# A decoder layer on 8 cores: the state-space input products read u from a layout made through DRAM, and the sample tokens' part is cut into small steps

### What does this kernel compute?

```python
# one layer: FFN 1, mixer (attention beside a state-space block), FFN 2, final norm
y = macaron_half_ffn(y, *ffn1)
q, k, v, u = split_projection(rmsnorm(y, mix_norm), w_in)
attn = swa_prompt(q, k, v, rel_bias, sinks)          # swa_sample for the sample group
ssm, s_re, s_im = s5_block(u, x0, *ssm_w)
y = y + jnp.concatenate([attn, ssm], axis=-1) @ w_out
y = macaron_half_ffn(y, *ffn2)

# s5_block: 32 groups of 16 channels, each driving 64 complex states
bu = jnp.einsum('blgc,gpc->blgp', ug, b_bar)          # the input products
bu = bu.at[:, 0].add(lam_bar * x0)
_, xs = lax.associative_scan(combine, (a, bu), axis=1)
y = jnp.real(jnp.einsum('gcp,blgp->blgc', c_mat, xs)) + d_skip * uf
y = jax.nn.gelu(y); y = y * jax.nn.sigmoid(y @ w_glu + b_glu)
```

### What was edited?

The input products' weights, BzR, are written once to DRAM and read back in place as BzU, with four residues of 32 channels on the 128 partitions. For each half and channel tile, u is written from uS to DRAM (`u_out`) and read back into one buffer ux in the same layout (`u_in`, four loads, released by the `z` that read the buffer last; `us_in`, 16 loads for the sample tokens). A product is then one matmul of 128 rows and 256 columns for each part, so that step `z` has 4 matmuls instead of 16, and `s_z` 32 instead of 128. The sample part is taken out of the stream of the prompt's part and advances one step per slot beside it: load, rotation, `s_z`, update, `s_y` for one channel tile in each of four slots, and the two halves of GELU.

```diff
+        self.bzd = self.nc.dram_tensor("scr_bz", [4, 32, 4, 4, 256], BF16).ap()
+        self.ud = self.nc.dram_tensor("scr_u", [2, 4, 4, 32, 4, 272], BF16).ap()
...
+        self.BzU = self.BzR[:].rearrange("p a b r g q -> p (a b r g q)").rearrange("p (k l r n) -> p k l r n", k=4, l=4, r=2)
+        self.ux = sb("ux_s", [128, 4, HN], BF16)
...
-        wB = self.hB[:, 0:5120].bitcast(F32)
-        self.sq4 = [wB[:, 1024 + 256 * i:1280 + 256 * i].rearrange("p (a b) -> p a b", a=16) for i in range(4)]
+        wB = self.hB[:, 5640:7688].bitcast(F32)
+        self.sq4 = [wB[:, 256 * i:256 * i + 256].rearrange("p (a b) -> p a b", a=16) for i in range(4)]
+        self.uxs = self.hB[:, 7720:7976].rearrange("p (k l b) -> p k l b", k=4, l=4)
...
+        samp = self.ssm_sample() if half else iter(())
...
                     inp.drain()
+                    for _ in samp:
+                        pass
...
                 else:
+                    next(samp, None)
                     ssm.pump(us)
...
             for kt in range(4):
                 t_last = group('u', kt, ti, S.uev)
+                if ti == tiles[-1]:
+                    self.add('u_out', half, kt)
                 yield 1.75 * TT[ti][1] / 512.0
...
     def ssm(self, half):
         S = self.S
         free = list(self.hfree[half])
+        self.add('u_in', half, 0, self.ux_had)
         tab = [list(free), list(free)]
         xb = [list(free) for _ in range(6)]
+        if half == 1:
+            for i in range(1, 5):
+                xb[i] = xb[i] + [(S.supd, 1)]
         self.add('tab', half, 0, tab[0] + self.tabs_out)
         self.add('tab', half, 1, tab[1] + self.tabs_out)
         if half == 0:
             self.add('x_zero', free)
-        else:
-            yield from self.ssm_sample(free)
...
             self.add('z', half, kt, pls, [self.bank[4 + pl % 2] for pl in pls])
             z_done.update(4 * kt + pl for pl in pls)
+            if k % 2:
+                self.ux_had = [(S.z, (half, 4 * kt + 3))]
+                if kt < 3:
+                    self.add('u_in', half, kt + 1, self.ux_had)
...
-    def ssm_sample(self, free):
+    def ssm_sample(self):
+
         S = self.S
-        self.add('s_z', [self.bank[4 + pl] for pl in range(4)])
-        yield 0.5
+        free = list(self.hfree[1])
+        self.add('us_in', free)
+        yield
         self.add('s_rot', free)
-        yield None
+        yield
+        self.add('s_z', self.bank[6])
+        yield
         self.add('s_add')
-        for pl in range(4):
-            self.bank[4 + pl] = [(S.supd, 2 * pl + 1)]
-        yield None
-        self.add('s_y', self.bank[6], self.rt[0])
-        yield None
+        self.bank[6] = [(S.supd, 1)]
+        yield
+        for kt in range(4):
+            self.add('s_y', kt, self.bank[7], self.rt[0])
+            yield
         self.add('s_gelu', 0)
-        yield None
+        yield
         self.add('s_gelu', 1)
-        self.bank[6] = [(S.sgel, 3)]
+        self.bank[7] = [(S.sgel, 3)]
         self.rt[0] = [(S.sgel, 3)]
-        yield 0.6
 
...
             elif kind == 'z':
                 half, kt, pls, had = a
+                en.wait_ge(S.dma('bzi'), (3, 3))
+                en.wait_ge(S.dma('ux'), (half, kt, 3))
+                for toks in had:
+                    en.after(toks)
+                for pl in pls:
+                    for r in range(2):
+                        mm = e.matmul(ps[4 + pl % 2][:, HN * r:HN * r + HN], m.BzU[:, kt, pl, r, :], m.ux[:, pl, 0:HN],
+                                      start=r == 0, stop=True, skip_group_check=True)
+                    mm.then_inc(*S.z((half, 4 * kt + pl)))
+
+            elif kind == 'y':
+                half, kt, had = a
                 en.wait_ge(S.setd, 'kin')
                 for ti in HALF[half]:
                     en.wait_ge(S.uev, (half, 'u', kt, ti))
-                for toks in had:
-                    en.after(toks)
-                for s in range(4):
-                    for r in range(2):
-                        for pl in pls:
-                            rows = slice(32 * pl, 32 * pl + 32)
-                            mm = e.matmul(ps[4 + pl % 2][:, HN * r:HN * r + HN], m.BzR[rows, kt, s, r, :, :].rearrange("p g q -> p (g q)"),
-                                          m.uS[kt][rows, s, 0:HN], start=s == 0 and r == 0, stop=s == 3, skip_group_check=True)
-                            if s == 3 and r == 1:
-                                mm.then_inc(*S.z((half, 4 * kt + pl)))
-
-            elif kind == 'y':
-                half, kt, had = a
                 en.wait_ge(S.ssm, (half, 4 * kt + 3, 'l'))
                 en.after(had)
                 for l in range(4):
@@ -1238,39 +1258,35 @@
 
             elif kind == 's_z':
                 had, = a
+                en.wait_ge(S.dma('bzi'), (3, 3))
+                en.wait_ge(S.dma('uxs'), (3, 3))
+                en.after(had)
+                for kt in range(4):
+                    for pl in range(4):
+                        for r in range(2):
+                            o = 128 * kt + 32 * pl + 16 * r
+                            mm = e.matmul(ps[6][:, o:o + 16], m.BzU[:, kt, pl, r, :], m.uxs[:, kt, pl, :],
+                                          start=o == 0, stop=True, skip_group_check=True)
+                mm.then_inc(*S.sz(0))
+
+            elif kind == 's_y':
+                kt, had, _ = a
+                ys = ps[7][:, 0:256].rearrange("p (k l b) -> p k l b", k=4, l=4)
                 en.wait_ge(S.setd, 'kin')
-                for kt in range(4):
-                    en.wait_ge(S.uev, (1, 'u', kt, 4))
-                for toks in had:
-                    en.after(toks)
-                for kt in range(4):
-                    for r in range(2):
-                        for s in range(4):
-                            for pl in range(4):
-                                rows = slice(32 * pl, 32 * pl + 32)
-                                o = 32 * kt + 16 * r
-                                mm = e.matmul(ps[4 + pl][:, o:o + 16], m.BzR[rows, kt, s, r, :, :].rearrange("p g q -> p (g q)"),
-                                              m.uS[kt][rows, s, HN:HN + 16], start=s == 0, stop=s == 3)
-                                if s == 3 and r == 1 and kt == 3:
-                                    mm.then_inc(*S.sz(pl))
-
-            elif kind == 's_y':
-                had, _ = a
-                ys = ps[6][:, 0:256].rearrange("p (k l b) -> p k l b", k=4, l=4)
+                en.wait_ge(S.uev, (1, 'u', kt, 4))
                 en.wait_ge(S.sxb, 0)
                 en.after(had)
-                for kt in range(4):
-                    for l in range(4):
-                        for r in range(2):
-                            for pl in range(4):
-                                e.matmul(ys[32 * pl:32 * pl + 32, kt, l, :], m.CpR[:, 4 * kt + pl, l, r, :], m.XbS[:, 4 * kt + pl, r, :],
-                                         start=kt == 0 and l == 0 and r == 0, stop=False, skip_group_check=True)
-                for kt in range(4):
-                    for l in range(4):
-                        for s in range(l + 1):
-                            mm = e.matmul(ys[:, kt, l, :], m.Kin[:, kt, l - s, :], m.uS[kt][:, s, HN:HN + 16],
-                                          start=False, stop=s == l, skip_group_check=True)
-                mm.then_inc(*S.sy(0))
+                for l in range(4):
+                    for r in range(2):
+                        for pl in range(4):
+                            e.matmul(ys[32 * pl:32 * pl + 32, kt, l, :], m.CpR[:, 4 * kt + pl, l, r, :], m.XbS[:, 4 * kt + pl, r, :],
+                                     start=kt == 0 and l == 0 and r == 0, stop=False, skip_group_check=True)
+                for l in range(4):
+                    for s in range(l + 1):
+                        mm = e.matmul(ys[:, kt, l, :], m.Kin[:, kt, l - s, :], m.uS[kt][:, s, HN:HN + 16],
+                                      start=False, stop=s == l, skip_group_check=True)
+                if kt == 3:
+                    mm.then_inc(*S.sy(0))
 
...
-                xv = m.x0[:].rearrange("p (k l) r b -> p k l r b", l=4)
-                qv = [c.rearrange("p (k l) b -> p k l b", l=4) for c in q]
-                for pl in range(4):
-                    zv = ps[4 + pl][:, 0:128].rearrange("p (k r b) -> p k r b", k=4, r=2)
-                    en.wait_ge(S.sz, pl)
-                    e.tensor_tensor(out=xv[:, :, pl, 0, :], in0=zv[:, :, 0, :], in1=qv[0][:, :, pl, :], op=add).then_inc(*S.supd(2 * pl))
-                    e.tensor_tensor(out=xv[:, :, pl, 1, :], in0=zv[:, :, 1, :], in1=qv[2][:, :, pl, :], op=add).then_inc(*S.supd(2 * pl + 1))
+                en.wait_ge(S.sz, 0)
+                zv = ps[6].rearrange("p (a r b) -> p a r b", a=16, r=2)
+                e.tensor_tensor(out=m.x0[:, :, 0, :], in0=zv[:, :, 0, :], in1=q[0], op=add).then_inc(*S.supd(0))
```

(54 more changed lines are left out.)

### Where does the old version spend its time?

How to read it: one execution, slowest core, us unless ns; L and a number is a source line. 1 busy time by engine, 2 the same in 40 slices (tenths; PEclk the granted TensorE clock), 3 DMA queues, 4 the chain that set the end, 5 groups by cost and what they waited for, 6 DMA issues and landing times.

```text
span 1301.9 us, 21868 instructions; the slowest of 8 cores (1291.9 to 1301.9 us)
## 1 busy us (share of the span) xinstructions
PE 1230.4 (95%) x7774; PEld 664.6 (51%) x7774; DVE 668.4 (51%) x1357; ACT 394.3 (30%) x686; POOL 127.1 (10%) x210
## 2 busy tenths in 40 slices
PE   4998999999999899999999799999989998999998
PEld 1443444445664466655556343344445555666666
DVE  3467755561586368643542185578724561222226
ACT  3435211642224422233432114431234441101123
POOL 1112110020000000011200000000011000110000
PEclk9999999999999999999999899999989998999999
DMA  9769743483543244354572253344354268564323
GB/s 192 158 115 225 136 71 66 79 102 38 102 86 65 34 82 89 68 78 66 76 83 44 56 105 52 63 84 87 76 88 82 33 156 150 87 110 80 65 34 138
DMA packets 62264, 117.35 MB, mean 90 GB/s; under 512 B 24072, under 2 KB 30632, under 8 KB 61872
## 3 DMA queue, kind: packets, MB, share of 16 engines
q0 software_dynamic: 43632, 80.79, 40.4%
q1 hardware_dynamic: 18528, 35.18, 9.2%
HBM read 183.39 MB, written 15.37 MB: 153 GB/s over the span
## 4 chain that ended last, share of the span: by engine, by line
PE 80%; DVE 7%; DMA 5%; issue 4%; ACT 4%; DVEq 0%; SPq 0%; ACTq 0%; POOLq 0%
PE ps L1133 42%; PE ps L1145 20%; PE ps L1157 2%; DMA wf<-wgu 2%; PE ps L1345 2%; PE psy L1345 2%; PE psy L1157 2%; DVE hA_s L1574 1%; PE ps L1218 1%; DMA xT_s<-xT 1%; DMA wf<-wd 1%; PE ps L1180 1%; DVE hB_s L1574 1%; PE psy L1198 1%; PE psy L1236 1%
## 5 line engine op out<-in xcount | busy, mean ns | idle before, releaser
L1133 PE MATMUL ps<-hB_s,wf 128*128 128x384 bf16 (+1 forms) x2112 | 331.5, 318 | 7.9 <-DMA wf<-wgu 4.8
L1133 PE MATMUL ps<-hA_s,wf 128*128 128x512 bf16 x1376 | 309.5, 386 | 9.2 <-issue 4.6
L1145 PE MATMUL ps<-aT_s,wf 128*128 128x512 bf16 (+4 forms) x1628 | 304.5, 343 | 3.7 <-DMA wf<-wd 2.6
L1583 DVE TENSOR_TENSOR aT_s<-ps,sg_s 128x512 bf16<-128x512 f32 (+2 forms) x220 | 130.3, 595 | 294.9 <-PE ps L1133 260.2
L1133 PEld LDWEIGHTS ps<-hB_s,wf 128*128 128x128 bf16 x2112 | 206.4, 98 | 130.0 <-issue 14.1
L1400 ACT ACTIVATE sg_s<-ps 128x512 f32<-128x512 f32 (+2 forms) x220 | 114.1, 522 | 480.5 <-PE ps L1133 472.5
L1145 PEld LDWEIGHTS ps<-aT_s,wf 128*128 128x128 bf16 x1628 | 155.0, 98 | 144.2 <-issue 20.0
L1133 PEld LDWEIGHTS ps<-hA_s,wf 128*128 128x128 bf16 x1376 | 135.2, 99 | 176.9 <-issue 24.6
L1591 DVE SCALAR_TENSOR_TENSOR xT_s<-ps,xT_s 128x512 f32<-128x512 f32 (+4 forms) x168 | 95.8, 573 | 173.6 <-PE ps L1145 173.4
L2054 POOL DMA_DIRECT2D wf<-wgu x87 | 46.6, 536 | 679.4 <-PE ps L1133 530.2
L1384 ACT ACTIVATE hB_s<-xT_s 128x384 bf16<-128x384 f32 (+3 forms) x104 | 47.5, 476 | 69.7 <-DVE xT_s L1591 46.5
(11 more groups left out here) (251 smaller groups left out, 983.7 us busy)
## 6 DMA issues: line engine op xcount, KB each, us to landing
wf<-wgu POOLq DMA_DIRECT2D x87, 512.0 KB, 6.2
wf<-wd POOLq DMA_DIRECT2D x59, 352.0 KB, 5.1
scr_tab<-hB_s SPq DMA_DIRECT2D x8, 512.0 KB, 5.4
hA_s<-scr_tab SPq DMA_DIRECT2D x16, 256.0 KB, 4.1
hB_s<-scr_tab SPq DMA_DIRECT2D x16, 256.0 KB, 4.6
yT<-xT_s SPq DMA_DIRECT2D x8, 512.0 KB, 6.8
xT_s<-xT SPq DMA_DIRECT2D x4, 768.0 KB, 7.1
wm_s<-wout POOLq DMA_DIRECT2D x12, 256.0 KB, 4.2
```

The lines of the kernel that those rows point to most:

```text
L1133: mm = e.matmul(ps[b][:, :n], w4[:, u, kc, :], m.hs(kc, ti), start=kc == 0, stop=kc == KC - 1)
L1145: mm = e.matmul(ps[b][:, :n], w3[:, jj, :], m.as_(jj, ti)[:, o:o + n], start=jj == 0, stop=jj == NJH - 1)
L1583: e.tensor_tensor(out=m.as_(jj, ti), in0=ps[UP_BANK[s]][:, :n], in1=m.sg[s % 2][:, :n], op=mul).then_inc(*S.prod(key))
```

### How long did it take before?

| what | value |
|---|---|
| time, median of 3 runs | 1301.0 us |
| the profiled execution, its own time | 1303.71 us |
| the profiled execution, span of the slowest core | 1301.9 us |
| spans of the 8 cores | 1291.9 to 1301.9 us |
| TensorE matmul busy | 1230.4 us (95%), 7,774 matmuls |
| VectorE busy | 668.4 us (51%) |
| ScalarE busy | 394.3 us (30%) |
| GpSimd busy | 127.1 us (10%) |
| mean granted TensorE clock, slowest core | 0.986 |
| chain that ended last, by engine | PE 80%, DVE 7%, DMA 5%, issue 4%, ACT 4% |

### What happened to the run time?

New time over old: 0.9922, so faster.

| | before | after |
|---|---|---|
| time, median | 1300.2 us | 1289.93 us |
| ratio after/before, 95% interval | | 0.9922 [0.9899, 0.9944] |
| spans of the 8 cores, profiled run | 1291.9 to 1301.9 us | 1279.8 to 1286.5 us |
| TensorE matmul busy, slowest core | 1230.4 us | 1218.0 us |
| TensorE idle for "issue" in the sample part, by core | 5.8 to 9.6 us | none over 0.3 us |

Some executions, of both kernels and of two variations, ran over 40 us longer with one die at a lower clock; every ratio and every other time quoted leaves those out, and without them the two medians of this table are 1299.39 and 1289.7 us.

The account below looks back on a forecast made before the run. The prediction took the kernel as bound by TensorE, busy 95% of the span. Its terms summed as -13.1 - 8.6 + 9 = -12.7 us, giving 1288 us, range 1274 to 1302.

Parts of the forecast that it names:

- Gaps in the sample part: Second half's entry to its state-space part: both TensorE issue gaps and slow matmuls behind go, 9.6 + 3.5 = 13.1 us.
- Full-width input products: Prompt input steps: 16 narrow matmuls (0.98 us) become four full ones (0.44 us); sixteen steps save about 8.6 us.
- The wait at the start of the second half: First reload of u there queues behind 16 sample loads; TensorE waits near 7 us, with 2 us of slow clock.
- The way to end slower: Every reload of u late, eight 5 us waits with 2 us slow clock, gaps kept: about 1348 us; chance 0.05.

### Why was the prediction right, and which term was mis-sized?

**The outcome and its main cause.** The kernel became 0.8% faster (1300.2 to 1289.93 us) because the sample tokens' small matmuls no longer stand in long rows in which TensorE used up its instructions before the next ones had come. With the small steps alone, and the narrow products of before, the kernel took 1288.35 us against 1298.5, the whole net gain. The full-width products gain about as much again, but a wait for u at the start of the second half spends it: with the loads issued earlier the changed kernel took 1278.5 us against 1299.57.

**Gaps in the sample part: right in kind.** The prediction took both idle stretches marked issue, and the slow matmuls behind each, as gone: 13.1 us. Measured with the steps alone: 10.2 us, or 9 to 14 us by the interval of its ratio (0.9895 to 0.9929), so that the time by itself does not show the term too large. The size was read from the core with the widest gaps, 9.6 us; the other seven had 5.8 to 8.3 us. It left open what the gaps were. Counted in TensorE's recorded instructions, they began at positions 9147 and 9403, 256 apart, on all six cores whose instructions are all recorded; in 15 of the 16 gaps of the eight cores one transfer of 16,384 bytes on the instruction queue began (in the other, 0.2 us ahead of it), and none between a core's two gaps. Putting the row of 128 narrow input products back, and only it, brought a gap of 1.7 to 3.5 us on all eight cores, at position 9147 on the six recorded in full, and cost over 7 us (1295.67 and 1296.23 us against 1288.35). Putting back the row of 168 output products cost nothing by itself (1289.07 us).

In all 25 gaps (these 16, the eight of the input row put back, and one of 1.03 us with the output row moved in the stream) TensorE's next instruction came 1.3 to 1.6 us after the end of that transfer: the gaps ended with it. How fast a row passes does not decide alone: the input row, 256 instructions with its weight loads, took 1.2 us before and 2.1 us when put back, and the output row takes about 2 us for 256. What went with a gap is when the transfer began: 0.3 to 3.6 us after the row's first matmul in all 25, and 0.2 to 2.6 us before it in the 15 output rows that showed no gap (eight with that row put back, seven with it moved). The Trainium skill, "Runtime: NRT & Kernel Launch", Instruction fetch mechanics, says that instructions come in 16 KiB blocks of 256; this trace agrees. It says too that fetching is hidden, as instructions are dispatched more slowly than they arrive; here they were not, and the gaps of up to 5.0 us decide.

**Full-width input products: right.** The prediction set 0.54 us for each of 16 steps, 8.6 us in all; the trace after shows 0.43 us of TensorE's time against 0.98, 8.8 us. From the small steps alone (ratio 0.9912) to the same steps with full-width products and no load waited for (0.9835) it is 0.0077 of 1300, 10 us give or take 3.

**The wait at the start of the second half: the term that was mis-sized.** The prediction said that the first reload of u would queue behind 16 small sample loads and hold TensorE "near 7 us with 2 us of slow clock". The wait was there, and it was the only reload of eight that was waited for; it measured 8.3 to 9.8 us by core. The 16 sample loads left 0.50 us apart and the four of u 0.45; the prediction had taken 0.34 us, from the key and value copies on the same queue, 3 us less for the 20. Against that, TensorE went on 1.8 us after the last load had left, where the prediction had 3 to 4 us to land, and its rows did not show that figure: two errors that partly cancel. The 32 matmuls behind the wait took 8.51 us instead of 7.07, with a granted clock of 0.50 just after it, 1.4 us where the prediction had 2. By the ratios with and without the waits (0.9922 and 0.9835) the price is 11 us give or take 4, by the slowest core's trace 8.34 + 1.44 = 9.8 us; the prediction had 9, so the size of the whole term was close and its parts were not. Moving only the reload ahead gave 1283.77 us: on three cores the sample's own loads were then late by 3.2 to 8.5 us, and the slowest core sets the time.

**The sum.** Gross, the prediction had 13.1 + 8.6 = 21.7 us of gain; with no load waited for the kernel gained about 21 us (ratio 0.9835). That is after the input steps' waits on VectorE had grown from 6.9 to 9.7 us, a term that the prediction did not have. Net, it had -12.7 us and the kernel did -10.3. The way to end slower, with every reload late, did not come: after the first step each load had a dozen microseconds, as the prediction said.

**What stays open.** Why the transfer of the next block begins as late as it does was not tried, nor why none fell between the two gaps of before, which were a dozen microseconds apart. With its start moved so that a block's end fell just inside it, the output row ran dry on one core of eight, for 1.03 us, at position 9403; that is one execution.

### What carries over to other kernels?

A long row of very small matmuls can leave TensorE idle with nothing to wait for: look for "issue" in front of a matmul, and for an instruction transfer that ends in the gap or just ahead of it, and split the row between larger matmuls. When a change passes data through DRAM, walk the issuing queue in order and ask what stands ahead of the load that is needed first; 16 loads of 4 KB cost more here than the products that they fed. Take a wait's price as its length and the slow stretch behind it.

### What had not been expected

- The place of a row in the instruction stream matters: idle stretches of three programs began exactly at positions 9147 or 9403, and all ended 1.3 to 1.6 us after a transfer on the instruction queue.
- A gap of only 1.03 us was followed by 64 matmuls in 15.66 us, against 13.98 without it.
- Small loads issued in a row left 0.50 us apart (7.94 us for 16), against 0.34 us for copies of 2 KB on the same queue.
